# A two-layer trunk in float32: first layer's projections dealt 24 products ahead, one tap on ScalarE, the right side between the gaps

## The diff under test

The projections are dealt 24 products (half a block) ahead of the periods: period -1 takes the first half of the first z block, each period up to the sixth ends with the first half of the next z, and the last period has 24 products fewer. The tables of period -1, of period 6 and of period 7 are changed to match. The first of the values' four taps moves from VectorE to ScalarE, at the start of a period. The right side of the recurrence's second chunk (n = 1) moves from the start of slot 3 to slot 2, between the two halves of the gaps.

```diff
+AHEAD = 24
-TAPS_AT = {0: (8, 9), 1: (10, 11), 13: (0,), 14: (1, 2), 16: (3,), 17: (4, 5), 19: (6, 7)}
+TAPS_AT = {0: (9,), 1: (10, 11), 13: (0,), 14: (1, 2), 16: (3,), 17: (4, 5), 19: (6, 7)}
-FILL_FIRST = (8, 8, 8, 7, 3, 7, 8, 9, 9, 9, 9, 8, 6, 5) + (4,) * 10
+FILL_FIRST = (8, 8, 9, 9, 5, 8, 9, 9, 10, 10, 9, 9, 6, 4, 3, 3, 7) + (6,) * 7
-FILL_6 = (6, 9, 10, 8, 2, 8, 10, 9, 9, 9, 8, 8) + (6,) * 7 + (8, 6, 6, 6, 3)
-FILL_7 = (10,) + (9,) * 23
+FILL_6 = (6, 9, 10, 8, 2, 8, 10, 9, 9, 7, 7, 7) + (6,) * 7 + (8, 6, 6, 7, 6)
+FILL_7 = (9,) + (8,) * 23
...
-        FILLS = {-1: ([(part, 1) for part in "qkv"], 0, in_all(FILL_FIRST))}
+        FILLS = {-1: ([(part, 1) for part in "qkv"] + [("z", 0)], 0, in_all(FILL_FIRST))}
         for t in range(H - 2):
-            FILLS[t] = ([("z", t)] + [(part, t + 2) for part in "qkv"], 0, in_all(SLOT_FILL if t > 0 else FILL_0))
+            FILLS[t] = ([("z", t)] + [(part, t + 2) for part in "qkv"] + [("z", t + 1)], AHEAD,
+                        [AHEAD + n for n in in_all(SLOT_FILL if t > 0 else FILL_0)])
         ENDING = [("z", H - 2), ("z", H - 1)] + [("early", cb) for cb in range(KB)]
-        FILLS[H - 2] = (ENDING, 0, in_all(FILL_6))
-        FILLS[H - 1] = (ENDING, sum(FILL_6), [sum(FILL_6) + n for n in in_all(FILL_7)])
+        FILLS[H - 2] = (ENDING, AHEAD, [AHEAD + n for n in in_all(FILL_6)])
+        FILLS[H - 1] = (ENDING, AHEAD + sum(FILL_6), [AHEAD + sum(FILL_6) + n for n in in_all(FILL_7)])
...
+            def first_tap_v(h):
+                col = 2 * H + h
+                if h > 0:
+                    tok_ready.wait(act, h - 1, 4)
+                act.wait_ge(proj_taken, FIRST["v", h] + 2)
+                A.activation(conv[:, 2], raw[:, 0, 0:T], ACT.Copy, scale=cols[:, col:col + 1]
+                             ).then_inc(convs.handle, 1)
...
+                    if s == 0 and t + 1 < H:
+                        first_tap_v(t + 1)
                     if t >= 0:
                         recur(t, s)
...
+            def right_side(t, n):
+                ks_ready.wait(dve, t, n)
+                tok_done.wait(dve, t, 2 if n < 4 else 4)
+                V.scalar_tensor_tensor(out=rhs[:, :], in0=psum[:, 2, 0:P], scalar=gates[:, t, 1, n:n + 1],
+                                       in1=v_beta[:, n, :], op0=ALU.mult, op1=ALU.add
+                                       ).then_inc(rhs_done.handle, 1)
+
             def recur(t, s):
                 n = s // 3
-                if s % 3 == 0 and n > 0:
-                    ks_ready.wait(dve, t, n)
...
+                if s % 3 == 0 and n > (1 if t + 1 < H else 0):
+                    right_side(t, n)
...
                     for half in (1, 0):
                         if half == 0:
+                            if h > 0:
+                                right_side(h - 1, 1)
                             gap_act.wait(dve, h, 1)
```

More of the change, by code:

```diff
@@ L1827, in conv_tap @@
                     if h > 0:
-                        if s == 2:
-                            tok_ready.wait(dve, h - 1, 4)
-                        elif s == 1:
+                        if s == 1:
                             norm_done.wait(dve, h - 1, 1)
```

## The program it belongs to

```
# layer 0: x += gated delta rule branch; layer 1: x += stick-breaking attention branch; then RMSNorm
# x is (1, 1024, 1024) float32; 8 heads of 128 in both layers
proj = rmsnorm(x) @ w_in                       # q, k, v, z and two logits per head
qkv = silu(causal_depthwise_conv(qkv, conv_w)) # 4 taps
q, k = l2norm(q) * 128 ** -0.5, l2norm(k)
beta, g = sigmoid(b), -exp(a_log) * softplus(a + dt_bias)
# delta rule by chunks: decay from cumsum(g), a triangular solve per chunk, then the recurrence
v_new = u_i - w_i @ S
o_i = qg_i @ S + a_i @ v_new
S = S * gl_i + kt_i.T @ v_new
o = rmsnorm(o) * silu(z)
x += o @ w_out
```

## The kernel as it stood

| | |
|---|---|
| device time, median of 3 runs | 1298.59 us (1297.47 to 1298.83) |
| profiled execution | 1298.68 us, span 1296.8 us |
| TensorE matmul busy | 1254.0 us, 97% |
| VectorE busy | 949.4 us, 73% |
| ScalarE busy | 705.7 us, 54% |
| GpSimd busy | 587.0 us, 45% |
| granted TensorE clock, mean | 0.995 |

### One profiled run, no edit

How to read it: one execution, slowest core, us unless ns; L and a number is a source line. 1 busy time by engine, 2 the same in 40 slices (tenths; PEclk the granted TensorE clock), 3 DMA queues, 4 the chain that set the end, 5 groups by cost and what they waited for, 6 DMA issues and landing times.

```text
span 1296.8 us, 18249 instructions
## 1 busy us (share of the span) xinstructions
PE 1254.0 (97%) x6701; PEld 1047.2 (81%) x6701; DVE 949.4 (73%) x1748; ACT 705.7 (54%) x1185; POOL 587.0 (45%) x380
## 2 busy tenths in 40 slices
PE   7998999999999999999999899999999999999997
PEld 5777788888888888878787688888888888887786
DVE  5588888878788888784339767887878777787313
ACT  6354556364646464644327566666666666765203
POOL 6533344433434443432127795646556474632400
PEclk9999999999999999999999899999999999999999
DMA  7311111111111120224216011311111111218503
GB/s 186 92 33 33 33 49 34 47 35 50 49 50 50 34 64 17 62 93 169 92 36 210 8 33 33 97 51 49 50 49 50 50 49 50 79 45 299 179 1 130
DMA packets 106858, 91.42 MB, mean 70 GB/s; under 512 B 3105, under 2 KB 92306, under 8 KB 106770
## 3 DMA queue, kind: packets, MB, share of 16 engines
q1 hardware_dynamic: 106770, 90.25, 23.0%
HBM read 66.65 MB, written 23.59 MB: 70 GB/s over the span
## 4 chain that ended last, share of the span: by engine, by line
PE 74%; DVE 13%; ACT 7%; issue 3%; DMA 1%; POOL 1%; SPq 0%; DVEq 0%; ACTq 0%
PE psum L533 22%; PE psum L703 22%; PE psum L717 5%; PE psum L2584 5%; PE psum L2558 4%; DVE late L1841 4%; PE psum L2571 2%; PE psum L2469 2%; DVE late L1838 2%; PE psum L2490 1%; ACT late L1362 1%; DVE dec L2008 1%; PE psum L2423 1%; PE psum L2500 1%; PE psum L2408 1%
## 5 line engine op out<-in xcount | busy, mean ns | idle before, releaser
L533 PE MATMUL psum<-u_hi,w_hi 128*128 128x512 f32 x640 | 259.7, 406 | 4.3 <-DVE u_lo L1695 1.7
L533 PE MATMUL psum<-u_hi,w_lo 128*128 128x512 f32 x640 | 258.2, 403 | 0.0
L533 PE MATMUL psum<-u_lo,w_hi 128*128 128x512 f32 x640 | 256.8, 401 | 0.0
L500 POOL TENSOR_TENSOR w_lo<-w_raw,w_hi 128x1024 fp32r<-128x1024 f32 (+1 forms) x45 | 107.8, 2395 | 250.2 <-ACT w_hi L495 238.1
L533 PEld LDWEIGHTS psum<-u_hi,w_hi 128*128 128x128 f32 x640 | 120.7, 189 | 29.5 <-issue 4.2
L533 PEld LDWEIGHTS psum<-u_hi,w_lo 128*128 128x128 f32 x640 | 120.6, 188 | 23.5 <-issue 1.7
L533 PEld LDWEIGHTS psum<-u_lo,w_hi 128*128 128x128 f32 x640 | 120.8, 189 | 20.9 <-issue 0.5
L1841 DVE SCALAR_TENSOR_TENSOR late<-raw,cols,late 128x1024 f32<-128x1024 f32 x72 | 120.9, 1679 | 1.9
L2155 DVE TENSOR_TENSOR_SCAN stick<-soft 128x1024 f32<-128x1024 f32 (+3 forms) x64 | 107.5, 1680 | 0.2
L641 POOL TENSOR_TENSOR w_lo<-w_raw_b,w_hi 128x512 fp32r<-128x512 f32 x40 | 57.3, 1432 | 107.8 <-ACT w_hi L625 107.8
L703 PE MATMUL psum<-u_hi,w_hi 128*128 128x512 f32 x240 | 97.0, 404 | 4.6 <-POOL w_lo L641 4.1
(11 more groups left out here) (308 smaller groups left out, 3194.9 us busy)
## 6 DMA issues: line engine op xcount, KB each, us to landing
w_raw<-in_a_w_in SPq DMA_DIRECT2D x33, 512.0 KB, 4.1
w_raw<-in_b_w_in SPq DMA_DIRECT2D x16, 512.0 KB, 5.4
w_raw_b<-in_b_w_in SPq DMA_DIRECT2D x16, 512.0 KB, 5.8
b_rows<-o_part SPq DMA_DIRECT2D x14, 512.0 KB, 3.8
o_rows<-o_part_a SPq DMA_DIRECT2D x12, 512.0 KB, 3.6
x_stage<-in_x SPq DMA_DIRECT2D x8, 512.0 KB, 7.4
out<-fin_o SPq DMA_DIRECT2D x8, 512.0 KB, 2.6
u_lo<-b_rows SPq DMA_DIRECT2D x7, 512.0 KB, 8.2
```

What stands on the lines that cost most here:

```text
L500: G.tensor_tensor(lo_tiles(key), raw_tiles(key), hi_tiles(key).bitcast(F32), ALU.subtract).then_inc(lo_done, 1)
L533: mm = PE.matmul(psum[:, half], (w_hi, w_hi, w_lo)[part][:, buffer(key), k], (u_hi, u_lo, u_hi)[part][:, k, half * HALF:(half + 1) * HALF] ...
```

## On the chip

New time over old: 1.0137, so slower.

The changed kernel takes 1316.16 us (median of 4 runs, 1315.76 to 1316.85) against 1298.61 us before: a ratio of 1.0137 (95% interval 1.0125 to 1.0150). It is 17.5 us slower, and lies above the range of the prediction. The profiled execution took 1315.76 us, with a span of 1313.9 us.

What follows compares the result with a forecast made beforehand. TensorE was taken to set the pace, so only its idle time could be gained. The terms 7 + 3.8 - 2 = 8.8 us off 1298.6 gave 1289.8 us, between 1285 and 1296.

Steps and rivals of the forecast that it cites:

- TensorE sets the pace, so only its idle time can be gained: Steady period, 481 to 548 us: TensorE is busy 66.08 of 67 us, so time falls only by its idle time.
- The tap on ScalarE and the earlier right side take 7 us off: Nine TensorE waits for the recurrence's right side, 7.7 us together: moving tap and right side removes 7 us.
- some 3.4 us earlier: Second chunk's right side: VectorE loses 2.94 us, perhaps 1 us back waiting for ScalarE; about 1.7 us of gaps and copy leave.
- The products put into the first period and taken from the last bring 3.8 us: Before the first recurrence: 24 products, 5.5 us, partly fill idle time and leave the last period; net gain 3.8 us.
- Its first half: Period ahead of the first recurrence: ten products fill a 2.65 us wait; the others lengthen it by some 1.7 us.
- Its second half: Last period, without idle time (24.00 of 24): loses 5.5 us of products; slots of eight still cover the recurrence's steps.
- The splits of weights in other slots cost 2 us: Splits in other slots: ScalarE copy of 1 us, GpSimd's 2.4 us beside masks or another tap; 2 us given back.
- 1.5 us in each of seven periods, 1301 us: Splits delay small solves or squares of k by 1.5 us per period, first period grows 5.5 us: 1301 us; slower 0.08.

## Review

### Why the prediction was wrong

**The main cause.** The kernel became 17.5 us slower because the work that prepares the next weights, a copy of 1 us on ScalarE and a subtraction of 2.4 us on GpSimd, is issued where a block of products ends. With the products dealt 24 ahead, blocks end in slots 2, 8, 13 and 20 of a steady period, and in all of these but slot 8 this work stands in front of operations that TensorE ends up waiting for: the decay mask, the level masks, the square of k and the copy of v_new. A steady period went from 69.8 to 72.6 us, 13.9 us over five. With only that preparation put back into its old slots in periods 0 to 5, and the products still ahead, a steady period took 68.8 us and the kernel 1296.5 us instead of 1316.2. The second cause is period 6, 8.0 us longer: TensorE came to the output blocks before the heads' results were back from DRAM and waited 6.0 us for the loads. Against it stand 6.1 us by which the last period became shorter.

**"TensorE sets the pace, so only its idle time can be gained": right as a bound on the gain.** It says nothing on how much idle time a change can add. TensorE was busy 66.08 of 67 us before; after, it stood still for 2.9 us of a steady period and 8.7 us of period 6.

**"The tap on ScalarE and the earlier right side take 7 us off": right in size, half right in its mechanism.** With both of them and no products ahead the kernel took 1289.9 us against 1298.8, 8.9 us less. The right side was to be ready some 3.4 us earlier (the terms given add up to 3.6), most of it from the 2.94 us that the tap takes beside GpSimd. It was ready 2.4 us earlier, 10.0 us into a steady period instead of 12.4, and 1.6 of these came from its own move past four gaps and a copy: with that alone, and the tap still at 2.95 us on VectorE, the wait of 0.79 us was gone as well. The tap's move gave 0.8 us, since VectorE then waited 0.91 us for ScalarE and the next three taps took 5.12 us beside GpSimd's subtraction instead of 3.93. It brought more elsewhere, above all in period 6 (2.8 us), for a reason that wasn't traced. So that the sum came out near 7 us is in part luck. The tap moved without the right side was not run, so it stays open whether that would have done in a steady period.

**"The products put into the first period and taken from the last bring 3.8 us": wrong.** Its first half, that the first period would grow by less than the 5.5 us of work put in, held: it grew by 1.85 us, for the 1.7 forecast. Its second half did too, taken alone: the last period became 6.1 us shorter. What was left out lies between the two. To have fewer products in the last period, TensorE must start the output blocks half a block earlier, in period 6, and these need the heads' results back from DRAM. The loads can't begin before the store of the sixth head has landed, 25.8 us into the period, and TensorE stood ready for them 28.5 us into it, where the six loads of u_lo took 5.6 to 13.2 us to land. With the products held back in period 6 instead, so that the output blocks began in their old slot, the thinner slots there left TensorE waiting for the recurrence: with that and the splits mended, one wait for a right side in period 6 was 3.78 us, of which some 1.6 us go with a subtraction on GpSimd that came to lie beside one of VectorE's additions. That kernel took 1291.6 us, against 1289.9 us with no products ahead, and the intervals of the two overlap. So the gain of 3.8 us isn't there. At the front the products do fill idle time: periods -1 and 0 together were only 0.7 us longer there than with no products ahead. But that idle time comes back in period 6, which took 64.6 us with 24 products fewer, against 63.3.

**"The splits of weights in other slots cost 2 us": the step that decided it, mis-sized by a factor of ten.** Putting them back brought 19.6 us. The cost was put down as a lump for the whole kernel, though it recurs in each period, and it was not traced what each split meets in its new slot. The tables said it: with 24 products done, z's 48 end in slot 2, where 6 + 9 + 11 = 26 more have been dealt, and slot 3 of GpSimd begins with the decay mask. In the kernel before, VectorE already waited 0.68 us for that very mask, so there was no slack for 2.4 us in front of it: VectorE waited 2.79 us. With this one split back in its old slot a steady period was 1.88 us shorter and the kernel 9.5 us faster; the later ones make the other 1.89 us of a steady period.

**The other side, "1.5 us in each of seven periods, 1301 us".** The other case named, that the splits delay the small solves or the squares of k by so much, is the mechanism that came about, but for the largest of the delays, that of the decay mask. It was given under half its size and a chance of 0.08; and its own terms, 7 us off and 10.5 us on, give 1302.1 us and not 1301. The measured delay against what the period could have been, 68.81 us, is 3.8 us in each of five periods.

### What to carry to other kernels

When filling work is dealt earlier, follow everything that is tied to its progress: here the copies and subtractions that prepare the next weights moved into slots where engines that take their work in program order had work on the critical chain. An engine that is busy 45% of the time can still hold up the chain, if a 2.4 us operation lands in front of the one that is waited for; a wait of 0.7 us on it in the old profile showed that there was no slack. So it is worth trying to tie such preparation to slots of its own instead of to the end of a block, which gave 19.6 us here. And work could be taken from the last stage only if the stage before could begin its own loads that much earlier. Look at the other engine too when a subtraction is put into a slot: here it made VectorE's operations beside it longer.

### What the runs showed of the hardware

Some operations of VectorE took far longer when a GpSimd operation was under way than alone. In the kernel before, the tap, 0.75 us as a rule, took 2.94 us when it began 0.01 us behind a GpSimd subtraction of 2.41 us; it ended 0.54 us behind it (period 5, at 479.70 us).

After the change the addition to o_sq, 0.68 us in the kernel before, took 2.25 us beside GpSimd's sums:

```profile
561.80 4.75 POOL L1127 TENSOR_TENSOR sumT<-upto,g_parts 128x1024 fp32r<-128x1024 f32 x2
...
564.85 2.25 DVE L1910 TENSOR_TENSOR o_sq<-o_sq,q_sq_second 128x512 f32<-128x512 f32 x1
```

GpSimd ended at 566.55 us and VectorE at 567.10, 0.55 us later. In both cases what VectorE still needed after GpSimd's end is a little less than its whole operation takes alone, as if it had hardly begun before. The Trainium skill says in "SBUF — State Buffer", section "SBUF: two separate sides", that VectorE and GpSimd share a pair of ports as an exclusive lock, when VectorE's operation is in a mode that uses two ports or has two inputs in SBUF (the latter only against a GpSimd operation that reads SBUF), and that whichever starts first has it for the whole instruction while the other fully blocks. The trace agrees that the other blocks, with these 0.54 and 0.55 us. Which of the two it is can't be told from the starts in the records: in period -1 of the kernel before the tap's record begins at 75.22 us, 0.03 us before that of GpSimd's subtraction, and it is still the tap that is long, 2.99 us.

So taking the tap off VectorE freed less than its 2.94 us. In the changed kernel the split in slot 20 pushed the sums into the next period, where they held up the addition instead, by 1.57 us. With the products not ahead the split lay where it was and the addition took its 0.68 us, but the three taps behind it took 1.19 us longer.
